# Attention head groups: all keys and queries before the three values, and one query in a score bank

## The edit

The order of the projections in a group was k0 q0 k1 v0 q1 k2 q2 v1 | scores of units 0 and 1 | v2, turns. It becomes k0 q0 k1 q1 k2 q2 v0 | scores of units 0 and 1 | v1 | turns | v2. The first query goes into bank 4, one of the banks of the scores of even units, and all values go into banks 2, 0 and 0. In the second half of a group `values(0)` comes after `scores(2)` and `values(1)` after `turn(2)`. ScalarE and VectorE follow with their `hi`, `lo`, `rope` and copies; on VectorE, both `lo` of the first two values' tiles stand ahead of the last rotation, and the `lo` of the next group's first query ahead of the copies of unit 2. The weights are loaded in the new order, since the loads follow `ATT`.

```diff
--- before.py
+++ after.py
@@ -58,8 +58,9 @@
 FF_PAIRS = DFF // 256
 GROUPS = 4
 UNITS = 4
-ATT = [("k", 0), ("q", 0), ("k", 1), ("v", 0), ("q", 1), ("k", 2), ("q", 2), ("v", 1), ("v", 2)]
-V_BANKS = [2, 3, 0]
+ATT = [("k", 0), ("q", 0), ("k", 1), ("q", 1), ("k", 2), ("q", 2), ("v", 0), ("v", 1), ("v", 2)]
+KQ_BANKS = [0, 4, 0, 1, 0, 1]
+V_BANKS = [2, 0, 0]
 SLOT = 2048
 CHUNKS = DEXP // 512
 PER_ITEM = 6 * CHUNKS
@@ -709,18 +710,16 @@
             def head_group(g, more):
 
 
-                kq = 1
-                for n in range(1, 8):
-                    kind, b = ATT[n]
-                    if kind == "v":
-                        token_major(V_BANKS[b], AT + n, hTkv, g, 9)
-                        continue
-                    if kq == 1:
-                        pe.wait_ge(o_evac, g * UNITS + 1)
-                    else:
-                        pe.wait_ge(kq_read, g * 6 + (kq - 1))
-                    feature_major(kq % 2, AT + n, hTkv if kind == "k" else hT, g, 9)
-                    kq += 1
+                feature_major(KQ_BANKS[1], AT + 1, hT, g, 9)
+                pe.wait_ge(kq_read, g * 6 + 1)
+                feature_major(KQ_BANKS[2], AT + 2, hTkv, g, 9)
+                pe.wait_ge(o_evac, g * UNITS + 1)
+                feature_major(KQ_BANKS[3], AT + 3, hT, g, 9)
+                pe.wait_ge(kq_read, g * 6 + 3)
+                feature_major(KQ_BANKS[4], AT + 4, hTkv, g, 9)
+                pe.wait_ge(kq_read, g * 6 + 4)
+                feature_major(KQ_BANKS[5], AT + 5, hT, g, 9)
+                token_major(V_BANKS[0], AT + 6, hTkv, g, 9)
 
                 def scores(u):
 
@@ -742,12 +741,16 @@
                             last = nc.tensor.transpose(score_bank(u, x, j * P, P), prob[qt][:, x, j * P:(j + 1) * P], ident)
                         last.then_inc(pT_ready, 1)
 
-                def values(u):
-
-                    pair, qt = unit(u)
+                def copied(u):
+
                     turned = (2, 3, 5, 6)[u]
                     pe.wait_ge(pT_dve, g * 6 + turned)
                     pe.wait_ge(pT_act, g * 6 + turned)
+
+                def values(u):
+
+                    pair, qt = unit(u)
+                    copied(u)
                     pe.wait_ge(o_evac, g * UNITS + (u + 1))
                     n = NBR * (qt + 1)
                     for j in range(n):
@@ -761,20 +764,24 @@
 
                 pe.wait_ge(rope_done, g * 6 + 6)
                 scores(0)
-                pe.wait_ge(va_copied, g * 3 + 2)
+                pe.wait_ge(va_copied, g * 3 + 1)
                 scores(1)
                 pe.wait_ge(kq_read, g * 6 + 5)
-                token_major(V_BANKS[2], AT + 8, hTkv, g, 9)
+                token_major(V_BANKS[1], AT + 7, hTkv, g, 9)
                 turn(0)
                 turn(1)
+                pe.wait_ge(va_copied, g * 3 + 2)
+                token_major(V_BANKS[2], AT + 8, hTkv, g, 9)
+                copied(0)
+                scores(2)
                 pe.wait_ge(va_copied, g * 3 + 3)
                 values(0)
-                scores(2)
-                values(1)
+                copied(1)
                 scores(3)
                 if more:
                     feature_major(0, AT + 9, hTkv, g, 9)
                 turn(2)
+                values(1)
                 turn(3)
                 values(2)
                 values(3)
@@ -1087,30 +1094,29 @@
                     nc.scalar.copy(mixedT[:, bass.ds(g * 2 + pair, 1), qt * P:(qt + 1) * P].rearrange("p x s -> p (x s)"),
                                    ps[:, 512 + u * P:512 + (u + 1) * P]).then_inc(o_evac, 1)
 
-                for n in range(2, 6):
-                    hi(AT + n, g, 9)
-                value_copy(0)
-                for n in range(6, 10):
+                for n in range(2, 9):
                     hi(AT + n, g, 9)
                 if not more:
                     act.wait_ge(o_evac, (GROUPS - 1) * UNITS + 1)
                     for j in range(3):
                         mixedT_cast(2 * j, 2)
-                value_copy(1)
-                hi(AT + 10, g, 9)
+                value_copy(0)
                 exps(0)
                 exps(1)
-                value_copy(2)
+                hi(AT + 9, g, 9)
+                value_copy(1)
                 turned(0)
                 turned(1)
+                hi(AT + 10, g, 9)
+                value_copy(2)
+                exps(2)
                 output(0)
-                exps(2)
+                exps(3)
+                turned(2)
                 output(1)
-                exps(3)
                 if not more:
                     act.wait_ge(o_evac, (GROUPS - 1) * UNITS + 3)
                     mixedT_cast(6, 1)
-                turned(2)
                 turned(3)
                 output(2)
                 output(3)
@@ -1412,7 +1418,7 @@
 
                 kind, b = ATT[KQ[j]]
                 buf = (kbuf if kind == "k" else qbuf)[b]
-                src = bank(j % 2).rearrange("p (a b) -> p a b", a=2)
+                src = bank(KQ_BANKS[j]).rearrange("p (a b) -> p a b", a=2)
                 used(n, g, per)
                 v.tensor_tensor(buf, src, two(cos), ALU.mult)
                 if j:
@@ -1464,14 +1470,13 @@
                                       score_bank(u, x, first * P, n * P).rearrange("p (a b) -> p a b", a=n)).then_inc(pT_dve, 1)
 
                 lo(AT + 2, g, 9)
-                lo(AT + 3, g, 9)
                 rope(1, AT + 1, g, 9)
-                lo(AT + 4, g, 9)
-                rope(2, AT + 2, g, 9)
-                lo(AT + 5, g, 9)
-                for j, n in ((3, 4), (4, 5), (5, 6)):
-                    lo(AT + n + 2, g, 9)
-                    rope(j, AT + n, g, 9)
+                for j in range(2, 6):
+                    lo(AT + j + 1, g, 9)
+                    if j == 5:
+                        lo(AT + 7, g, 9)
+                    rope(j, AT + j, g, 9)
+                lo(AT + 8, g, 9)
                 if not more:
                     for j in range(3):
                         mixedT_rest(2 * j, 2, j + 1)
@@ -1486,9 +1491,9 @@
                 row_max(3)
                 normalise(2)
                 normalise(3)
+                lo(AT + 10, g, 9)
                 turned(2)
                 turned(3)
-                lo(AT + 10, g, 9)
                 if more:
                     rope(0, AT + 9, g, 9)
```

## The program it belongs to

```python
kv = (rms_norm(h, kv_norm) @ w_kv).reshape(B, S, 2, N_BRANCH, ATT_HEADS, ATT_HEAD_DIM)
keys = [rope(kv[:, :, 0, i], pos) for i in range(N_BRANCH)]
values = [kv[:, :, 1, i] for i in range(N_BRANCH)]
q = (rms_norm(h, attn_norm[1]) @ w_q).reshape(B, S, N_BRANCH, ATT_HEADS, ATT_HEAD_DIM)
for i, (_, dil) in enumerate(((128, 1), (512, 4), (2048, 16))):
    o_i, lse_i = dilated_branch(rope(q[:, :, i], pos) * ATT_SCALE, keys[i], values[i], dil)
o = sum(softmax(lses) * outs)            # = one softmax over the three masked score blocks
h = h + o.reshape(B, S, D_MODEL) @ w_out
```

## Baseline

| what | before |
|---|---|
| time, median of 3 (lowest to highest) | 1645.53 us (1645.16 to 1649.49) |
| profiled execution: its time; its span | 1645.22 us; 1643.4 us |
| TensorE, VectorE, ScalarE, GpSimd busy, share of span | 96%, 81%, 61%, 5% |
| 470 to 537 us (about one group): TensorE, VectorE busy | 64.54 us, 58.29 us of 67.00 us |
| GpSimd addition, L1699, 128x512 | 20 of them, mean 3397 ns |
| wait of the scores (L732) for the last rotation (L1426) | 4.0 us in 4 waits, longest 1.4 us |
| wait of the next group's first query (L551) for an output copy (L1087) | 1.5 us in 3 waits, longest 0.5 us |
| wait of `values` (L757) for turned copies (L1080) | 1.5 us in 7 waits, longest 0.2 us |
| wait of `values` (L757) for an output copy (L1087) | 1.9 us in 4 waits, longest 0.5 us |

### Its profile

The page is one execution under the profiler, slowest core; times in us unless marked ns, Lnnn a source line. Parts: engine busy times, 40 slices in busy tenths (PEclk is TensorE's granted clock), DMA queues, the critical chain, the costliest instruction groups (busy, mean ns, idle before and its releaser), DMA issues.

```text
span 1643.4 us, 24745 instructions
## 1 busy us (share of the span) xinstructions
PE 1585.3 (96%) x9332; PEld 1377.9 (84%) x9332; DVE 1323.1 (81%) x1211; ACT 1009.5 (61%) x844; POOL 88.6 (5%) x43
## 2 busy tenths in 40 slices
PE   6998999989999998899999999999999999999997
PEld 6996999979999896788888888888888888888886
DVE  5786555579889885688898988888988888988887
ACT  5565443443443444477777777777777777777775
POOL 0000000003214130000000000000000000000000
PEclk9999999999999998799999999999999999999999
DMA  7353555536234236589999999999999999999992
GB/s 284 115 196 122 205 195 188 211 135 231 97 134 162 93 129 257 217 340 377 386 383 377 381 363 370 391 375 375 390 361 376 389 369 374 384 362 373 411 372 101
DMA packets 66236, 466.33 MB, mean 284 GB/s; under 512 B 7409, under 2 KB 7665, under 8 KB 11153
## 3 DMA queue, kind: packets, MB, share of 16 engines
q1 hardware_dynamic: 64224, 458.80, 71.8%
q0 software_dynamic: 1968, 6.95, 1.6%
HBM read 459.43 MB, written 6.29 MB: 283 GB/s over the span
## 4 chain that ended last, share of the span: by engine, by line
PE 60%; issue 33%; POOL 4%; DVE 1%; DMA 1%; ACT 0%; SPq 0%; POOLq 0%; DVEq 0%
PE ps L551 19%; PE ps L552 19%; PE ps L553 19%; POOL arena L1699 4%; PE ps L852 1%; DMA gain<-in_gains 1%; PE ps L804 0%; PE ps L840 0%; PE ps L742 0%; PE ps L897 0%; DVE split L1216 0%; PE ps L543 0%; SPq L433 0%; DVE arena L1422 0%; PE ps L820 0%
## 5 line engine op out<-in xcount | busy, mean ns | idle before, releaser
L1216 DVE TENSOR_TENSOR split<-raw,split 128x2048 fp32r<-128x2048 f32 x373 | 860.9, 2313 | 171.7 <-ACT split L933 168.3
L933 ACT CAST split<-raw 128x2048 fp32r<-128x2048 f32 x373 | 712.5, 1911 | 286.2 <-PE ps L553 285.1
L551 PE MATMUL ps<-split,frarena 128*128 128x512 f32 (+1 forms) x1656 | 633.6, 383 | 3.3 <-DVE frarena L1352 2.0
L553 PE MATMUL ps<-split,frarena 128*128 128x512 f32 (+1 forms) x1656 | 626.8, 379 | 0.0
L552 PE MATMUL ps<-split,frarena 128*128 128x512 f32 (+1 forms) x1656 | 626.7, 378 | 0.0
L551 PEld LDWEIGHTS ps<-split,frarena 128*128 128x128 f32 x1656 | 311.1, 188 | 61.4 <-DVE split L1216 2.2
L553 PEld LDWEIGHTS ps<-split,frarena 128*128 128x128 f32 x1656 | 311.0, 188 | 60.4
L552 PEld LDWEIGHTS ps<-split,frarena 128*128 128x128 f32 x1656 | 311.3, 188 | 56.9
L551 PE MATMUL ps<-hT,split 128*128 128x256 f32 x672 | 189.1, 281 | 7.9 <-DVE hT L1235 6.5
L552 PE MATMUL ps<-hT,split 128*128 128x256 f32 x672 | 187.7, 279 | 0.0
L553 PE MATMUL ps<-hT,split 128*128 128x256 f32 x672 | 187.7, 279 | 0.0
(11 more groups left out here) (212 smaller groups left out, 1208.4 us busy)
## 6 DMA issues: line engine op xcount, KB each, us to landing
raw<-in_moe_w_gate SPq DMA_DIRECT2D x96, 1024.0 KB, 6.8
raw<-in_moe_w_up SPq DMA_DIRECT2D x96, 1024.0 KB, 6.9
raw<-in_moe_w_down SPq DMA_DIRECT2D x88, 1024.0 KB, 7.1
raw<-in_w_kv SPq DMA_DIRECT2D x24, 1024.0 KB, 6.0
raw<-in_hgrn_w_in SPq DMA_DIRECT2D x16, 1024.0 KB, 6.1
cst<-in_moe_w_up SPq DMA_DIRECT2D x16, 1024.0 KB, 6.9
cst<-in_moe_w_down SPq DMA_DIRECT2D x16, 1024.0 KB, 5.9
raw<-in_dil_w_q SPq DMA_DIRECT2D x12, 1024.0 KB, 8.5
```

The costliest lines, as they stand in the source:

```text
L551: mm(out, stationary(0), moving(0), start=start, stop=False, **more)
L553: return mm(out, stationary(1), moving(0), start=False, stop=stop, **more)
L933: nc.scalar.copy(split[:, SPLIT_OF[n], 0, :], raw_of(n)).then_inc(hi_ready, 1)
L1216: v.tensor_tensor(split[:, s, 1, :], raw_of(n), split[:, s, 0, :].bitcast(F32), ALU.subtract).then_inc(split_ready, 1)
```

## A guess before measuring

TensorE was taken as nearly always busy, VectorE close behind and late on keys and queries. 3.4 us lost less 0.9 back gave 2.5 us (or 1.5) a group, 6 to 10 in all, 8 taken: 1653.5 us, between 1644.5 and 1661.

## Measured

Slower: a run takes 0.61% more time than it did.

The changed kernel takes 1655.83 us (median of 4, 1653.84 to 1657.08), beside 1645.35 us for the kernel before: a ratio of 1.0061, with a 95% interval of 1.0042 to 1.0080, so about 10 us slower.

A forecast was written before the change was run, and what follows sets the result against it.

The forecast's parts named there:

- The chain's length: Attention group, first query's end to the last rotation's end: 32.2 us; before, scores could start after 34.4 us.
- The period of 6.30 us: Keys and queries on VectorE: a rotation and one low part repeat every 6.30 us, sine products waiting for GpSimd's addition.
- What the new order costs, and what comes back: Each attention group: TensorE idles 4.3 us against 0.9, 3.4 us more; about 0.9 us given back, net 2.5 us.
- old waits: Removed in each group: next query's bank wait, 0.5 us, and one or two 0.2 us waits for turned copies.
- The step that was mis-sized: Total over four attention groups: 2.5 or 1.5 us net each, so 6 to 10 us slower, 8 us taken.
- The lower end: Four attention groups lose 6 us, at 1.5 us each, if the pair of low parts takes 4.6 us.
- the row that the sum leaned on: Profile row of the kernel before for two low parts in a pair, taken as 5.6 us before the last rotation.
- Nothing behind attention changes: All parts of the kernel after the attention groups: claimed to keep their time, with no change.
- The way to the other side: Attention: low parts stay ahead of TensorE, only the last rotation is waited for, removed waits remain as gain: 1642 us.

## Afterwards

### Why the prediction was right, and what it mis-sized

The forecast was 1653.5 us, 8 us slower, with a range of 1644.5 to 1661 us; 1655.83 us was measured, 10.5 us above the kernel before in the same series. Direction and mechanism held, and the size was 2 us short.

**The main cause.** In each attention group VectorE and GpSimd work a chain from the end of the first query's projection to the last rotation, and the scores wait for its end. The change moved the second value projection, v1, behind the scores, so that TensorE has five projections to do under this chain where it had six; it stands idle for the rest. Part of that idle time is spent ahead of projections whose low part (what VectorE subtracts out of a rounded weight tile) comes late. With v1 put back ahead of the scores the kernel took 1649.67 us, and with v1 back and the low parts one tile earlier 1642.60 us, where the changed kernel took 1655.83 us. With the old order of projections, low parts and rotations and all the rest of the change it took 1642.10 us: the whole loss is the new order, and the rest is a gain.

**The chain's length** was forecast as 32.2 us from the end of the first query, after 34.4 us before. On TensorE's timeline it is 32.5 us (437.90 to 470.42 us), and before it was 34.7 us (435.13 to 469.82 us). This step held.

**The period of 6.30 us** of a rotation and a low part held in the new row: 6.29 and 6.30 us. It is set by both engines: with a second buffer for the sine products, so that VectorE need not wait for GpSimd's last addition, the period fell to 5.85 to 5.97 us and the time to 1650.03 us.

**What the new order costs, and what comes back.** The forecast was 4.3 us idle under the chain where 0.9 us had stood, so 3.4 us more in a group, less 0.9 us of old waits: a net of 2.5 us. In the second group the 32.5 us hold five projections, which take 5.44 or 5.65 us each by TensorE's pace and 27.6 us together, so TensorE lost 4.9 us there. Of these the profile shows 1.97 us as waits on low parts and 1.63 us as the wait of the scores. The other 1.3 us are the price of stopping: two projections that start 6.31 us apart with a wait of 0.58 us hold 5.44 us of work, which leaves 0.29 us, and there were five stops. Before, six projections of 33.5 us in all stood in 34.7 us, a loss of 1.2 us. So the new order costs 3.7 us in that group; the group went from 66.44 to 69.14 us, a net of 2.70 us, and 1.0 us came back. The kernel with the old order of projections and the rest of the change says the same from the other side, with 65.38 us: 3.76 us for the order and 1.06 us for the rest. That split is good only to some 0.8 us, since all nine of its projections ran at TensorE's slower pace and only five of nine in the other two.

**The step that was mis-sized** is the last one, "6 to 10 us for four groups ... I take 8 us". The lower end stood for two low parts in 4.6 us, but the row that the sum leaned on had 5.59 us for such a pair, and in the changed kernel the pair ahead of the last rotation took 5.59 or 5.60 us in every group. By that row alone the forecast would have been 10 us. The sum also gave all four groups one price, and that the total of 10.7 us comes near four times the second group's 2.7 us is partly luck. The last group lost 3.8 us (65.04 to 68.84 us). There the low part that was moved ahead of the copies of unit 2 (2.28 us on VectorE) made TensorE wait 1.44 us before values of unit 2, and the scores, which had waited only 0.48 us, now waited 1.63 us. The granted clock hides some of that group's loss: in the kernel before it stood at 0.51 from 621 to 624 us, and in the changed kernel it did not fall there. The first group lost only 1.5 us; its scores had waited 1.41 us already and now waited 1.85 us. Together attention grew from 273.20 to 283.94 us.

**"Nothing behind attention changes"** held: 1015.98 us before, 1016.06 us after.

**The way to the other side**, 1642 us if low parts stayed ahead of TensorE, did not come: 17 projections waited for theirs, 0.6 us at most, 7.8 us in all. When low parts were put one tile earlier without any other change, these waits vanished but for one, and the second group fell from 69.14 to 67.26 us, but the time only to 1654.17 us. In its trace the scores then waited longer for the last rotation in the third and fourth groups, and behind these waits of 2.09 and 2.16 us the granted clock fell to 0.50 for some 3 us; whether that is all of the missing gain is open.

### What to carry to other kernels

Where several engines share a stage, take the slower engine's chain as the ruler: mark its start and the instruction that waits for its end, and count how much of the fast engine's work lies between the two. Work moved out from between them costs as much as the chain then outlasts what is left there, even though no engine has more to do: here one projection of 5.6 us was moved out, and about 3.7 us a group were lost. Work that needs the slow engine little (here a value projection: one low part, no rotation) belongs between pieces that need it much. And when a wait of TensorE ends with VectorE, look at what VectorE itself stood idle for just before: here 0.46 us for GpSimd in each period, which one more buffer took away (1650.03 us for 1655.83 us).

### What the runs showed of the hardware

GpSimd's addition of 128x512 takes 1.30 us when VectorE is idle and 3.4 us when a low part, which has two SBUF inputs, starts 0.05 us ahead of it. GpSimd's timeline of the changed kernel:

```profile
433.14 1.30 POOL L1704 TENSOR_TENSOR arena<-arena 128x512 f32<-128x512 f32 x1 [38.31 <-DVE arena L1428]
441.68 3.39 POOL L1704 TENSOR_TENSOR arena<-arena 128x512 f32<-128x512 f32 x1 [7.24 <-DVE arena L1428]
```

The second one started beside the low part of 441.63 to 443.92 us and ended 1.15 us after it, which is nearly its whole length alone. It is the same the other way: of the two low parts that took 5.59 us together, the first started ahead of an addition (460.51 us against 460.56 us) and kept the usual 2.29 us, and the second met the addition still running and took 3.39 us. The product with the cosines, which reads PSUM and one SBUF table, kept its 0.69 us beside a GpSimd addition (443.95 us, in the addition of 441.68 to 445.07 us). The Trainium skill, page "SBUF — State Buffer", section "Who interferes with whom", says that a VectorE instruction with two SBUF inputs contends with a GpSimd instruction that reads SBUF, that such contention is an exclusive lock, and that one with at most one SBUF input, outside the modes that use two ports, does not contend. This case's trace agrees, with 1.30 against 3.39 us for the addition and 0.69 us kept for the cosine product. Of the mean of 3.4 us in the profile some 2.1 us are thus a wait and not the operation's price.

TensorE's granted clock fell to 0.50 (1.2 GHz) for some 3 us right behind a wait of 2.09 us at the scores, and not behind one of 1.67 us, in the execution with the low parts one tile earlier. A wait costs more than its length when that happens: the group took 69.02 instead of 67.26 us. In the same execution it fell behind a wait of 2.16 us, in the kernel with v1 back and the low parts earlier behind one of 2.03 us (0.62 from 381 to 384 us), and in the one with the old order and the rest kept behind one of 2.09 us (0.55 from 405 to 408 us); the changed kernel's longest wait at the scores, 1.85 us, left it at 1.00. It did not happen each time: in the changed kernel a wait of 2.26 us in the fourth group stands in a stretch whose mean clock is 1.00.

TensorE ran the 128x256 matmuls of a projection at one of two paces, 113 or 118 ns from start to start, at a granted clock of 1.00, in the kernel before as in the changed one. The second group before had its first three projections and its last at 113 ns and the other five at 118 ns. What chooses the pace was not found. Over one projection of 48 matmuls it is 0.2 us, and over a group it can hide or feign a gain: between the kernels above, the number of slow projections in the second group went from one to nine, which is 1.7 us.
